# Two chunk threads in the RG-LRU part of a streaming-encoder layer, with temporaries of their own

## The chip, the cores and the metric

One Trainium2 chip, all 8 cores. Each core computes one of the 8 batch entries on its own; nothing passes between cores. The metric is the device time of the slowest core in microseconds, the median of several runs.

## The reference

One layer: an adaLN-modulated RMSNorm, an input projection, then two groups of heads side by side, an output projection, and a gated ConvFFN. The part that matters here is the RG-LRU group (sequence 2048, 512 channels):

```python
splits = [D_RNN, 2 * D_RNN, 2 * D_RNN + D_ATT, 2 * D_RNN + 2 * D_ATT]
...
    xc = causal_dwconv(xr, conv_w, conv_b)          # 4 taps along the sequence
    xb = xc.reshape(bsz, seq, RNN_BLOCKS, RNN_BLOCK_W)
    r = jax.nn.sigmoid(jnp.einsum('bsnc,ncd->bsnd', xb, wa).reshape(bsz, seq, D_RNN) + ba)
    i = jax.nn.sigmoid(jnp.einsum('bsnc,ncd->bsnd', xb, wx).reshape(bsz, seq, D_RNN) + bx)
    log_a = RG_C * r.astype(jnp.float32) * jax.nn.log_sigmoid(lam.astype(jnp.float32))
    a = jnp.exp(log_a)
    mult = jnp.sqrt(-jnp.expm1(2.0 * log_a))
    bterm = mult * (i * xc).astype(jnp.float32)
    ...
    _, h = lax.associative_scan(combine, (a, bterm), axis=1)     # h[t] = a[t] h[t-1] + b[t]
    return h.astype(xr.dtype) * jax.nn.gelu(gr)
```

The other group is chunked attention over q, k, v. The five slices xr, gr, q, k, v come from one input projection.

## The kernel before

Everything is kept with channels on the 128 partitions and the sequence along the free dimension. A small scheduler (`sch.op`) collects each engine's instructions in the order in which the Python code emits them, and adds the semaphore waits that follow from the reads and writes of named buffers (`Buf`). An engine runs its list in that order. A buffer is tracked as a whole: `b_q[mc]` stands for all 2048 columns of a block, so that the four evictions into it wait for one another.

The stretch around the change is a merge of two generators. `ga` is `rglru_all()`: four blocks of 128 channels (`j`), each in two chunks of 1024 columns (`hf`), eight chunks one after the other. `gb` is `inproj_rest()`: 16 units each of gr (with a GELU written out as square, multiply, tanh, multiply), q, k and v, then eight modulation pieces, then attention. A unit is eight matmuls into one of the PSUM banks 0 to 2 in turn, and an eviction, on ACT for even units and on DVE for odd ones. One round emits one step of `ga`, then two units of `gb`:

```python
        while not (da and db):
...
                    next(ga)
...
                for _ in range(2):
...
                        next(gb)
```

A chunk has four steps: (1) the conv, its first term on ACT and three more on DVE, into `t_acc` and then `t_xcb`; (2) two gate matmul groups, `wabd` into banks 4 and 5 and `wxbd` into banks 6 and 7, tanh of both into `t_A` and `t_C`, and two exponentials into `t_B` and `t_A`; (3) the product into `t_C`, the square root in `t_B`, the second product, the scan into `t_D`, and the copy of its last column as carry; (4) the product into `gg`, which holds the GELU of gr. So 8 chunks take 32 rounds, beside which exactly the 64 units of gr, q, k and v are emitted.

The weights come in pieces of 1024 KB through a ring of three slots (`wring`), issued on POOL's queue when the piece three before has been used. Behind the five w_in pieces come eight ada_w pieces for the modulation. All PE work is in `mm_group` (L314), ACT's in `act` (L295), DVE's mostly in `stt` (L307), `tt` (L298) and `ts` (L302).

Of the kernel before, what the change touches and what calls it, by code (L numbers as in the profile page):

```python
# [5 lines left out]
F32 = mybir.dt.float32  # L6
BF16 = mybir.dt.bfloat16
ALU = mybir.AluOpType
AF = mybir.ActivationFunctionType

S = 2048
D = 1024
# [94 lines left out]
def build_program(debug=False, stop_at=None):  # L107
    nc = bass.Bass("TRN2", target_bir_lowering=False)
    sch = Sched()

    def din(name, shape):
        return nc.dram_tensor(name, list(shape), F32, kind="ExternalInput").ap()
# [9 lines left out]
    cw = din("cw", [128, 16])  # L122
    cb = din("cb", [128, 4])
# [28 lines left out]
    def alloc(name, shape, dt, at=None):  # L152
        nbytes = int(np.prod(shape[1:])) * (4 if dt == F32 else 2)
        if at is None:
            at = off[0]
            off[0] += (nbytes + 31) // 32 * 32
            assert off[0] <= SB_END, (name, off[0])
        return nc.alloc_sbuf_tensor_at(name, list(shape), dt, offset=at)
# [5 lines left out]
    def pslot(name, n):  # L164
        PC[name] = (pc[0], n)
        pc[0] += n
        assert pc[0] <= 576
        return prm[:, PC[name][0]:PC[name][0] + n]
# [9 lines left out]
    p_cw = pslot("cw", 16)  # L178
    p_cb = pslot("cb", 4)
    p_ba = pslot("ba", 4)  # L180
    p_bx = pslot("bx", 4)
    p_lam = pslot("lam", 4)
    p_cl = pslot("cl", 4)
    p_cl2 = pslot("cl2", 4)
# [3 lines left out]
    p_carry = pslot("carry", 4)  # L188
# [3 lines left out]
    b_prm = {k: Buf("prm_" + k) for k in PC}  # L192
# [6 lines left out]
    wabd = alloc("wabd", [128, 512], BF16)  # L199
    wxbd = alloc("wxbd", [128, 512], BF16)  # L200
    b_wabd, b_wxbd = Buf("wabd"), Buf("wxbd")
# [7 lines left out]
    xrp = alloc("xrp", [128, 4, 2056], BF16, at=XR0)  # L209
    gg = alloc("gg", [128, 4, 2048], BF16, at=XR0 + 16448)  # L210
# [5 lines left out]
    b_xr = [Buf("xr%d" % i) for i in range(4)]  # L216
    b_gg = [Buf("gg%d" % i) for i in range(4)]
# [7 lines left out]
    b_v = [Buf("v%d" % i) for i in range(16)]  # L225
    TMP0 = off[0]
    t_acc = alloc("t_acc", [128, 1024], F32)
    t_xcb = alloc("t_xcb", [128, 1024], BF16)
    t_A = alloc("t_A", [128, 1024], F32)
    t_B = [alloc("t_B%d" % i, [128, 1024], F32) for i in range(2)]  # L230
    t_C = alloc("t_C", [128, 1024], F32)
    t_D = alloc("t_D", [128, 1024], F32)
    b_acc, b_xcb, b_A, b_C, b_D = Buf("acc"), Buf("xcb"), Buf("A"), Buf("C"), Buf("D")
    b_B = [Buf("B0"), Buf("B1")]
    rstd = alloc("rstd", [128, 2048], F32, at=TMP0)
    sqb = [alloc("sqb%d" % i, [128, 2048], BF16, at=TMP0 + 8192 + 4096 * i) for i in range(2)]
    b_rstd = Buf("rstd")
    b_sq = [Buf("sq0"), Buf("sq1")]
# [5 lines left out]
    b_et = [Buf("et0"), Buf("et1")]  # L244
    gt = [alloc("gt%d" % i, [128, 512], F32) for i in range(2)]
    b_gt = [Buf("gt0"), Buf("gt1")]
    rden = alloc("rden", [128, 512], F32)
    b_rden = Buf("rden")
    STAGEA_END = off[0]

    off[0] = STAGE0
# [25 lines left out]
    psum = nc.alloc_psum_tensor("psum", [128, 4096], F32)  # L277
    b_bank = [Buf("bank%d" % i) for i in range(8)]

    def bank(i, n=512, c0=0):  # L280
        return psum[:, i * 512 + c0:i * 512 + c0 + n]
# [7 lines left out]
    def act(out, in_, func, reads, writes, bias=None, scale=None):  # L289
        kw = {}  # L290
        if bias is not None:
            kw["bias"] = bias
        if scale is not None:
            kw["scale"] = scale
        return sch.op("act", lambda h, o=out, i=in_, f=func, kw=kw: h.activation(o, i, f, **kw), reads=reads, writes=writes)  # L295

    def tt(eng, out, a, b, op, reads, writes):
        return sch.op(eng, lambda h, o=out, a=a, b=b, op=op: h.tensor_tensor(o, a, b, op), reads=reads, writes=writes)  # L298
# [7 lines left out]
    def stt(eng, out, a, s, b, op0, op1, reads, writes):  # L306
        return sch.op(eng, lambda h, o=out, a=a, s=s, b=b, op0=op0, op1=op1: h.scalar_tensor_tensor(o, a, s, b, op0, op1),  # L307
                      reads=reads, writes=writes)

    def mm_group(mms, reads, writes):  # L310
        def fn(h, mms=mms):
            ins = None
            for (o, l, r, st, sp_) in mms:
                ins = h.matmul(o, l, r, start=st, stop=sp_)  # L314
            return ins
        return sch.op("pe", fn, reads=reads, writes=writes)
# [17 lines left out]
    def _chk(name):  # L334
        if stop_at == name:
            raise _Stop()

    try:
# [100 lines left out]

        _chk('p1')  # L440
        sch.alias(b_xr + b_gg + b_q + b_k, b_x)
        sch.alias([b_acc, b_xcb, b_A, b_C, b_D] + b_B, b_sq + [b_rstd] + b_et)
        for j in range(4):
            sch.op("dve", lambda h, j=j: h.memset(xrp[:, j, 0:8], 0.0), writes=[b_xr[j]])

# [60 lines left out]
                    inproj_fm(piece, mc, t)  # L506

        _chk('p2a')
        def rglru_chunk(j):
            for hf in range(2):  # L510
                c0 = hf * 1024
                act(t_acc[:], xrp[:, j, 8 + c0:8 + c0 + 1024], AF.Identity, [b_xr[j], b_prm["cw"], b_prm["cb"]], [b_acc],
                    bias=p_cb[:, j:j + 1], scale=p_cw[:, j * 4 + 3:j * 4 + 4])
                for k in range(3):
                    src = xrp[:, j, 5 + k + c0:5 + k + c0 + 1024]
                    if k < 2:
                        stt("dve", t_acc[:], src, p_cw[:, j * 4 + k:j * 4 + k + 1], t_acc[:], ALU.mult, ALU.add,
                            [b_xr[j], b_prm["cw"], b_acc], [b_acc])
                    else:
                        stt("dve", t_xcb[:], src, p_cw[:, j * 4 + k:j * 4 + k + 1], t_acc[:], ALU.mult, ALU.add,  # L520
                            [b_xr[j], b_prm["cw"], b_acc], [b_xcb])
                yield
                mm_group([(bank(4 + t), wabd[:, j * 128:(j + 1) * 128], t_xcb[:, t * 512:(t + 1) * 512], True, True) for t in range(2)],
                         [b_wabd, b_xcb], [b_bank[4], b_bank[5]])
                mm_group([(bank(6 + t), wxbd[:, j * 128:(j + 1) * 128], t_xcb[:, t * 512:(t + 1) * 512], True, True) for t in range(2)],
                         [b_wxbd, b_xcb], [b_bank[6], b_bank[7]])
                act(t_A[:], psum[:, 2048:3072], AF.Tanh, [b_bank[4], b_bank[5], b_prm["ba"]], [b_A], bias=p_ba[:, j:j + 1], scale=0.5)
                act(t_C[:], psum[:, 3072:4096], AF.Tanh, [b_bank[6], b_bank[7], b_prm["bx"]], [b_C], bias=p_bx[:, j:j + 1], scale=0.5)
                act(t_B[hf][:], t_A[:], AF.Exp, [b_A, b_prm["cl2"]], [b_B[hf]], bias=p_cl2[:, j:j + 1], scale=p_cl2[:, j:j + 1])
                act(t_A[:], t_A[:], AF.Exp, [b_A, b_prm["cl"]], [b_A], bias=p_cl[:, j:j + 1], scale=p_cl[:, j:j + 1])  # L530
                yield
                stt("dve", t_C[:], t_C[:], 1.0, t_xcb[:], ALU.add, ALU.mult, [b_C, b_xcb], [b_C])
                act(t_B[hf][:], t_B[hf][:], AF.Sqrt, [b_B[hf]], [b_B[hf]], bias=1.0 / 16, scale=-1.0 / 16)
                tt("dve", t_C[:], t_C[:], t_B[hf][:], ALU.mult, [b_C, b_B[hf]], [b_C])
                sch.op("dve", lambda h, j=j: h.tensor_tensor_scan(t_D[:], t_A[:], t_C[:], p_carry[:, j:j + 1], ALU.mult, ALU.add),  # L535
                       reads=[b_A, b_C, b_prm["carry"]], writes=[b_D])
                sch.op("dve", lambda h, j=j: h.tensor_copy(p_carry[:, j:j + 1], t_D[:, 1023:1024]), reads=[b_D], writes=[b_prm["carry"]])
                yield
                tt("dve", gg[:, j, c0:c0 + 1024], gg[:, j, c0:c0 + 1024], t_D[:], ALU.mult, [b_gg[j], b_D], [b_gg[j]])
                yield  # L540

        TR = {0: (0, 1), 1: (0, 3), 2: (0, 5), 3: (0, 7), 4: (0, 7), 5: (2, 7), 6: (4, 7), 7: (6, 7)}
        pi = [0]
# [66 lines left out]
        def inproj_rest():  # L610
# [15 lines left out]
                mod_piece(i)  # L626
                yield
            yield from attention()

        def rglru_all():  # L630
            for j in range(4):
                yield from rglru_chunk(j)

        ga, gb = rglru_all(), inproj_rest()
        da = db = False
        while not (da and db):
# [189 lines left out]
        for hf in range(2):  # L826
            h2h = h2b[hf]
            bh2 = b_h2[hf]
            for f in range(NFC):
                for part in range(2):  # L830
# [7 lines left out]
                    for t in range(2):  # L838
                        for kc in range(8):
# [16 lines left out]
                           reads=[b_halo[1 - hf]], writes=[bhz[0]])  # L856
# [150 lines left out]
```

How the kernel before makes its waits and increments, by code:

```python
            def body(h, ops=ops, e=e):  # L918
                for waits, fn, dma in ops:
                    for s_, c_ in waits:
                        h.wait_ge(sems[s_], c_)
                    if fn is None:
                        continue
                    ins = fn(h)
                    if dma is not None:
                        ins.then_inc(sems[dma], 16)
                    else:
                        ins.then_inc(sems[e], 1)
```

## Time and profile before

| | |
|---|---|
| median of 3 runs | 1170.13 us (1169.94 to 1232.74) |
| profiled execution, its own time | 1169.52 us |
| span of its slowest core (core 3) | 1167.9 us; the 8 cores 1159.2 to 1167.9 |
| mean granted TensorE clock, core 3 | 0.911 |
| busy in the span | PE 859.6 us (74%), DVE 604.6 (52%), ACT 478.2 (41%), POOL 283.2 (24%) |
| ACT_TABLE_LOAD | 25, mean 1283 ns |

Times below are microseconds from the start of the span of core 3. PE is TensorE's matmuls, DVE VectorE, ACT ScalarE, POOL GpSimd. The granted clock is a share of full speed, 1.00 for 2.4 GHz and 0.50 for 1.2 GHz. In brackets behind an instruction stands how long its engine sat idle before it, and whose end ended that. Busy shares over the whole span mix stages with different limits, so the stretch is read by itself.

### The profile page before, as it was taken

What the parts mean: (1) busy time and instruction counts of PE and PEld (TensorE: products, weight loads), DVE (VectorE), ACT (ScalarE), POOL (GpSimd) and SP (SyncE); (2) the same over time, 40 slices, a digit from 0 to 9 for tenths busy, and PEclk for the clock granted to TensorE, in tenths of its full rate; (3) what the DMA queues carried; (4) which work ended last, traced back from release to release, by engine and by line L of the source; (5) the groups of instructions that cost most, each with busy time, mean ns of one, the idle gap of its engine ahead of it and who ended that gap; (6) DMA issues with size and microseconds to landing.
All of it is one profiled execution on the core that took longest, in us unless ns stands there. A gap on an engine that the chain in (4) does not pass through costs nothing.

```text
span 1167.9 us, 13334 instructions; the slowest of 8 cores (1159.2 to 1167.9 us)
## 1 busy us (share of the span) xinstructions
PE 859.6 (74%) x4416; PEld 362.9 (31%) x4416; DVE 604.6 (52%) x746; ACT 478.2 (41%) x660; POOL 283.2 (24%) x225
## 2 busy tenths in 40 slices
PE   0519567776418889797279999799699964876992
PEld 0204222332213333243034444344244421332441
DVE  0062566657202554422468898633668696693114
ACT  1462545564305656321455555312256643331112
POOL 0100000000110000002026655521235585563211
PEclk9999887999758999899589999899899998987997
DMA  9980502202594000001947778789948579633763
GB/s 169 267 118 1 82 0 37 36 0 36 67 157 66 1 1 1 1 1 30 185 69 76 72 73 84 76 142 144 151 41 81 69 149 201 65 36 34 74 68 144
DMA packets 168435, 90.70 MB, mean 78 GB/s; under 512 B 140336, under 2 KB 161200, under 8 KB 167344
## 3 DMA queue, kind: packets, MB, share of 16 engines
q0 software_dynamic: 158576, 56.14, 44.4%
q1 hardware_dynamic: 9792, 33.71, 9.8%
q8 instruction: 37, 0.61, 0.2%
q14 instruction: 30, 0.25, 0.1%
HBM read 137.58 MB, written 8.39 MB: 125 GB/s over the span
## 4 chain that ended last, share of the span: by engine, by line
PE 50%; DVE 18%; DMA 15%; ACT 8%; issue 6%; DVEq 1%; POOL 1%; SPq 0%; ACTq 0%; POOLq 0%
PE psum L314 50%; DVE cacc L307 7%; DMA wring<-ada_w 6%; DMA uring<-w_up 2%; DMA x2h<-xT 2%; DVE t_acc L307 2%; DMA ntmp<-xT 2%; DVE t_D L535 2%; DMA dring<-w_down 2%; ACT pbuf L295 1%; DVE xfull L307 1%; ACT L295 1%; DMA xfull<-xT 1%; DVE gt L307 1%; DVE ntmp L307 1%
## 5 line engine op out<-in xcount | busy, mean ns | idle before, releaser
L314 PE MATMUL psum<-h2h,uring 128*128 128x512 bf16 x1408 | 315.8, 386 | 54.3 <-DVE cacc L307 20.3
L307 DVE SCALAR_TENSOR_TENSOR cacc<-psum,prm,cacc 128x1022 f32<-128x1022 f32 x176 | 227.2, 1291 | 60.9 <-ACT cacc L295 45.2
L314 PEld LDWEIGHTS psum<-h2h,uring 128*128 128x128 bf16 x1408 | 138.7, 99 | 230.5 <-issue 72.9
L314 PE MATMUL psum<-hy,wring 128*128 128x512 bf16 x640 | 159.8, 403 | 48.5 <-ACT hy L295 21.3
L314 PE MATMUL psum<-gbuf,dring 128*128 128x512 bf16 x704 | 163.2, 393 | 29.3 <-POOL gbuf L298 17.5
L287 POOL DMA_DIRECT2D uring<-w_up x88 | 80.1, 913 | 287.3 <-issue 202.0
L298 POOL TENSOR_TENSOR gbuf<-cacc,cacc 128x1024 bf16<-128x1024 f32 x44 | 103.6, 2354 | 117.2 <-DVE prm L855 93.5
L314 PEld LDWEIGHTS psum<-gbuf,dring 128*128 128x128 bf16 x704 | 70.2, 100 | 120.3 <-issue 43.7
L314 PEld LDWEIGHTS psum<-hy,wring 128*128 128x128 bf16 x640 | 64.7, 103 | 137.6 <-issue 73.7
L295 ACT ACTIVATE cacc<-psum,prm 128x1024 f32<-128x1024 f32 x88 | 106.1, 1206 | 0.0
L295 ACT ACTIVATE pbuf<-psum 128x1024 bf16<-128x1024 f32 (+1 forms) x112 | 77.3, 704 | 52.2 <-PE psum L314 50.7
L592 DVE RECIPROCAL rden<-psum 128x512 f32<-128x512 f32 x16 | 53.7, 3358 | 70.3 <-PE psum L314 70.3
L307 DVE SCALAR_TENSOR_TENSOR x2h<-psum,prm,x2h 128x512 f32<-128x512 f32 x32 | 24.0, 751 | 119.2 <-PE psum L314 119.2
L307 DVE SCALAR_TENSOR_TENSOR cacc<-prm,cacc 128x2 f32<-128x2 f32 x176 | 72.1, 410 | 9.2
L295 ACT ACTIVATE prm<-psum 128x2 f32<-128x2 f32 x176 | 22.2, 170 | 129.1 <-PE psum L314 115.5
L295 ACT ACT_TABLE_LOAD x25 | 32.1, 1283 | 92.7 <-PE psum L314 73.7
L295 ACT ACTIVATE cacc<-cacc 128x1024 f32<-128x1024 f32 x44 | 46.5, 1058 | 49.4 <-DVE prm L855 27.4
L287 POOL DMA_DIRECT2D dring<-w_down x48 | 41.4, 877 | 104.1 <-PE psum L314 104.1
L295 ACT ACTIVATE sq<-x2h 128x1024 bf16<-128x1024 f32 x24 | 25.2, 1053 | 101.3 <-DVE x2h L307 79.8
L314 PE MATMUL psum<-Etab,ident_bf 128*128 128x512 bf16 (+1 forms) x224 | 51.0, 310 | 0.0
L314 PE MATMUL psum<-c_bf,wring 128*128 128x1 bf16 x384 | 11.9, 165 | 49.5 <-DMA wring<-ada_w 46.5
L314 PE MATMUL psum<-pbuf,vt 128*64 128x512 bf16 (+1 forms) x224 | 37.1, 323 | 13.8 <-ACT pbuf L295 12.1
(86 smaller groups left out, 785.2 us busy)
## 6 DMA issues: line engine op xcount, KB each, us to landing
uring<-w_up POOLq DMA_DIRECT2D x88, 256.0 KB, 5.5
wring<-ada_w POOLq DMA_DIRECT2D x12, 1024.0 KB, 18.3
xfull<-xT SPq DMA_DIRECT2D x8, 1024.0 KB, 14.8
x2h<-xT SPq DMA_DIRECT2D x16, 512.0 KB, 10.4
dring<-w_down POOLq DMA_DIRECT2D x32, 256.0 KB, 5.9
ntmp<-xT SPq DMA_DIRECT2D x16, 512.0 KB, 5.9
outT<-x2h SPq DMA_DIRECT2D x16, 512.0 KB, 3.8
wring<-w_in POOLq DMA_DIRECT2D x5, 1024.0 KB, 17.9
```

The lines of the kernel that those rows point to most:

```text
L287: return sch.op("pool", lambda h, o=out, i=in_: h.dma_start(out=o, in_=i), reads=reads, writes=writes, dma=sem)
L295: return sch.op("act", lambda h, o=out, i=in_, f=func, kw=kw: h.activation(o, i, f, **kw), reads=reads, writes=writes)
L298: return sch.op(eng, lambda h, o=out, a=a, b=b, op=op: h.tensor_tensor(o, a, b, op), reads=reads, writes=writes)
L307: return sch.op(eng, lambda h, o=out, a=a, s=s, b=b, op0=op0, op1=op1: h.scalar_tensor_tensor(o, a, s, b, op0, op1), reads=reads, writes=w ...
L314: ins = h.matmul(o, l, r, start=st, stop=sp_)
L535: sch.op("dve", lambda h, j=j: h.tensor_tensor_scan(t_D[:], t_A[:], t_C[:], p_carry[:, j:j + 1], ALU.mult, ALU.add), reads=[b_A, b_C, b_pr ...
L592: sch.op("dve", lambda h, db_=db_: h.reciprocal(rden[:], bank(db_)), reads=[b_bank[db_]], writes=[b_rden])
```

## The change

The eight chunks are no longer done one after the other. Thread 0 takes blocks j = 0 and 1, thread 1 takes j = 2 and 3, and the two advance together through four stages `st`, each stage one chunk of each thread. `t_xcb`, `t_A`, `t_C` and `t_D` get a second copy; `t_B`, which had two copies by `hf`, is now indexed by thread; `t_acc` stays single. Each thread has two PSUM banks (4 and 5, or 6 and 7), used first for the `wabd` gate and then, once tanh has read them, for the `wxbd` gate; before, the two gates had a pair of banks each. A stage has eight steps, so there are again 32 rounds with two units in each: (1, 2) `rg_s1` of thread 0 and 1, the conv and at once the `wabd` gate matmuls; (3) `rg_s2a` of both, tanh and the `wxbd` gate matmuls; (4, 5) `rg_s2` of each, tanh and two exponentials; (6) `rg_s3a` of both, first product and square root; (7, 8) `rg_s3b` of each, second product, scan, carry and product into `gg`. The operations and their sizes are the same.

```diff
-    t_xcb = alloc("t_xcb", [128, 1024], BF16)
-    t_A = alloc("t_A", [128, 1024], F32)
+    t_xcb0 = alloc("t_xcb", [128, 1024], BF16)
+    t_A0 = alloc("t_A", [128, 1024], F32)
...
+    t_xcb2 = [t_xcb0, alloc("t_xcb1", [128, 1024], BF16)]
+    t_A2 = [t_A0, alloc("t_A1", [128, 1024], F32)]
+    t_C2 = [t_C0, alloc("t_C1", [128, 1024], F32)]
+    t_D2 = [t_D0, alloc("t_D1", [128, 1024], F32)]
...
-        def rglru_chunk(j):
...
+        def rg_geo(th, st):
+            return 2 * th + st // 2, st % 2
+        def rg_s1(th, st):
+            j, hf = rg_geo(th, st)
+            c0 = hf * 1024
+            xcb, bx_ = t_xcb2[th], b_xcb2[th]
+            act(t_acc[:], xrp[:, j, 8 + c0:8 + c0 + 1024], AF.Identity, [b_xr[j], b_prm["cw"], b_prm["cb"]], [b_acc],
+                bias=p_cb[:, j:j + 1], scale=p_cw[:, j * 4 + 3:j * 4 + 4])
+            for k in range(3):
+                src = xrp[:, j, 5 + k + c0:5 + k + c0 + 1024]
+                if k < 2:
+                    stt("dve", t_acc[:], src, p_cw[:, j * 4 + k:j * 4 + k + 1], t_acc[:], ALU.mult, ALU.add,
+                        [b_xr[j], b_prm["cw"], b_acc], [b_acc])
+                else:
+                    stt("dve", xcb[:], src, p_cw[:, j * 4 + k:j * 4 + k + 1], t_acc[:], ALU.mult, ALU.add,
+                        [b_xr[j], b_prm["cw"], b_acc], [bx_])
+            gb_ = 4 + 2 * th
+            mm_group([(bank(gb_ + t), wabd[:, j * 128:(j + 1) * 128], xcb[:, t * 512:(t + 1) * 512], True, True) for t in range(2)],
+                     [b_wabd, bx_], [b_bank[gb_], b_bank[gb_ + 1]])
+        def rg_s2a(th, st):
+            j, hf = rg_geo(th, st)
+            gb_ = 4 + 2 * th
+            xcb, bx_ = t_xcb2[th], b_xcb2[th]
+            act(t_A2[th][:], psum[:, gb_ * 512:gb_ * 512 + 1024], AF.Tanh, [b_bank[gb_], b_bank[gb_ + 1], b_prm["ba"]], [b_A2[th]],
+                bias=p_ba[:, j:j + 1], scale=0.5)
+            mm_group([(bank(gb_ + t), wxbd[:, j * 128:(j + 1) * 128], xcb[:, t * 512:(t + 1) * 512], True, True) for t in range(2)],
+                     [b_wxbd, bx_], [b_bank[gb_], b_bank[gb_ + 1]])
+        def rg_s2(th, st):
+            j, hf = rg_geo(th, st)
+            gb_ = 4 + 2 * th
+            A, C, bA, bC = t_A2[th], t_C2[th], b_A2[th], b_C2[th]
+            act(C[:], psum[:, gb_ * 512:gb_ * 512 + 1024], AF.Tanh, [b_bank[gb_], b_bank[gb_ + 1], b_prm["bx"]], [bC], bias=p_bx[:, j:j + 1], scale=0.5)
+            act(t_B[th][:], A[:], AF.Exp, [bA, b_prm["cl2"]], [b_B[th]], bias=p_cl2[:, j:j + 1], scale=p_cl2[:, j:j + 1])
+            act(A[:], A[:], AF.Exp, [bA, b_prm["cl"]], [bA], bias=p_cl[:, j:j + 1], scale=p_cl[:, j:j + 1])
+        def rg_s3a(th, st):
+            stt("dve", t_C2[th][:], t_C2[th][:], 1.0, t_xcb2[th][:], ALU.add, ALU.mult, [b_C2[th], b_xcb2[th]], [b_C2[th]])
+            act(t_B[th][:], t_B[th][:], AF.Sqrt, [b_B[th]], [b_B[th]], bias=1.0 / 16, scale=-1.0 / 16)
+        def rg_s3b(th, st):
+            j, hf = rg_geo(th, st)
+            c0 = hf * 1024
+            A, C, Dd = t_A2[th], t_C2[th], t_D2[th]
+            bA, bC, bD = b_A2[th], b_C2[th], b_D2[th]
+            tt("dve", C[:], C[:], t_B[th][:], ALU.mult, [bC, b_B[th]], [bC])
+            sch.op("dve", lambda h, j=j, Dd=Dd, A=A, C=C: h.tensor_tensor_scan(Dd[:], A[:], C[:], p_carry[:, j:j + 1], ALU.mult, ALU.add),
+                   reads=[bA, bC, b_prm["carry"]], writes=[bD])
+            sch.op("dve", lambda h, j=j, Dd=Dd: h.tensor_copy(p_carry[:, j:j + 1], Dd[:, 1023:1024]), reads=[bD], writes=[b_prm["carry"]])
+            tt("dve", gg[:, j, c0:c0 + 1024], gg[:, j, c0:c0 + 1024], Dd[:], ALU.mult, [b_gg[j], bD], [b_gg[j]])
+        def rglru_all():
+            for st in range(4):
+                for th in range(2):
+                    rg_s1(th, st)
+                    yield
+                for th in range(2):
+                    rg_s2a(th, st)
                 yield
...
+                for th in range(2):
+                    rg_s2(th, st)
+                    yield
+                for th in range(2):
+                    rg_s3a(th, st)
                 yield
...
+                for th in range(2):
+                    rg_s3b(th, st)
+                    yield
...
-        def rglru_all():
-            for j in range(4):
-                yield from rglru_chunk(j)
```

## Rows read from the trace of the kernel before

**Rows 1.** Windows: length; busy of PE, PEld, DVE, ACT, POOL; clock, DMA share, GB/s.
```profile
226.80:267.60 40.80, 30.14 (x137) 12.80 (x136) 24.95 (x24) 22.82 (x24) 0.87 (x1) 1.00 0.17 26
304.30:352.00 47.70, 7.71 (x259) 7.31 (x256) 4.36 (x12) 0.00 (x0) 6.99 (x8) 0.54 1.04 142
```

**Rows 2.** Chain of waits in order of time, 116 to 268 us: start, duration, what.
```profile
116.30 1.28 DVE t_acc L307
...
186.51 1.29 DVE t_acc L307
...
209.16 1.29 DVE t_xcb L307
...
218.94 1.07 ACT t_B L295
220.17 1.23 DVE t_C L298
...
226.80 1.29 DVE t_acc L307
...
267.62 1.29 DVE t_acc L307
```

**Rows 3.** Timeline of ACT in one chunk: start, duration, instruction, idle before.
```profile
211.26 1.28 ACT L295 ACT_TABLE_LOAD   x1 [4.13 <-PE psum L314]
212.56 1.12 ACT L295 ACTIVATE t_A<-psum,prm 128x1024 f32<-128x1024 f32 x1
213.57 1.11 ACT L295 ACTIVATE t_C<-psum,prm 128x1024 f32<-128x1024 f32 x1
...
215.90 1.24 ACT L295 ACTIVATE t_A<-t_A,prm 128x1024 f32<-128x1024 f32 x1
217.05 0.58 ACT L295 ACTIVATE qs<-psum 128x512 bf16<-128x512 f32 x1
```

**Rows 4.** Timeline of DVE: first and last of 16 memsets; then the same chunk.
```profile
190.53 0.11 DVE L607 MEMSET Etab<- 64x64 bf16 x1
...
193.82 0.11 DVE L608 MEMSET Etab<- 64x64 bf16 x1
...
206.38 2.67 DVE L307 SCALAR_TENSOR_TENSOR t_acc<-xrp,prm,t_acc 128x1024 f32<-128x1024 bf16 x2 [0.25 <-ACT t_acc L295]
...
217.80 0.69 DVE L302 TENSOR_SCALAR qs<-psum 128x512 bf16<-128x512 f32 x1 [6.76 <-ACT qs L295]
218.41 1.22 DVE L307 SCALAR_TENSOR_TENSOR t_C<-t_C,t_xcb 128x1024 f32<-128x1024 f32 x1
...
224.74 1.22 DVE L298 TENSOR_TENSOR gg<-gg,t_D 128x1024 bf16<-128x1024 bf16 x1
```

**Rows 5.** Timeline of PE in the same chunk.
```profile
210.59 0.59 PE L314 MATMUL psum<-t_xcb,wabd 128*128 128x512 bf16 x2 [2.42 <-DVE t_xcb L307]
...
211.45 5.34 PE L314 MATMUL psum<-hy,wring 128*128 128x512 bf16 x24
```

**Rows 6.** Windows of PE around idle stretches; PE busy (matmuls), granted clock.
```profile
186.00:189.00 3.00, 0.00 (x0) 1.00 1.11 136
190.70:195.80 5.10, 5.08 (x13) 0.50 0.38 62
196.00:208.10 12.10, 12.10 (x56) 1.00 0.00 1
208.20:210.60 2.40, 0.01 (x1) 1.00 0.00 0
```

**Rows 7.** Timeline of two GELU units: first square, last tanh, last product.
```profile
129.46 0.58 ACT L295 ACTIVATE gt<-psum 128x512 f32<-128x512 f32 x1
...
133.17 0.63 ACT L295 ACTIVATE gt<-gt 128x512 f32<-128x512 f32 x1 [1.07 <-DVE gt L307]
133.97 0.69 DVE L307 SCALAR_TENSOR_TENSOR gg<-gt,psum 128x512 bf16<-128x512 f32 x1 [0.90 <-ACT gt L295]
```

**Rows 8.** Timeline of PE at the end of the in-projection, and in the modulation.
```profile
299.01 5.34 PE L314 MATMUL psum<-wring,hy 128*128 128x512 bf16 x24 [0.98 <-ACT vt L295]
...
316.65 0.99 PE L314 MATMUL psum<-c_bf,wring 128*128 128x1 bf16 x32 [7.64 <-DMA wring<-ada_w]
```

More of the change, by code:

```diff
@@ L227, in build_program @@
     t_acc = alloc("t_acc", [128, 1024], F32)
-    t_xcb = alloc("t_xcb", [128, 1024], BF16)
-    t_A = alloc("t_A", [128, 1024], F32)
+    t_xcb0 = alloc("t_xcb", [128, 1024], BF16)
+    t_A0 = alloc("t_A", [128, 1024], F32)
     t_B = [alloc("t_B%d" % i, [128, 1024], F32) for i in range(2)]
-    t_C = alloc("t_C", [128, 1024], F32)
-    t_D = alloc("t_D", [128, 1024], F32)
-    b_acc, b_xcb, b_A, b_C, b_D = Buf("acc"), Buf("xcb"), Buf("A"), Buf("C"), Buf("D")
+    t_C0 = alloc("t_C", [128, 1024], F32)
+    t_D0 = alloc("t_D", [128, 1024], F32)
+    b_acc = Buf("acc")
     b_B = [Buf("B0"), Buf("B1")]
+    b_xcb2 = [Buf("xcb0"), Buf("xcb1")]
+    b_A2 = [Buf("A0"), Buf("A1")]
+    b_C2 = [Buf("C0"), Buf("C1")]
+    b_D2 = [Buf("D0"), Buf("D1")]
     rstd = alloc("rstd", [128, 2048], F32, at=TMP0)
@@ L441, in build_program @@
         sch.alias(b_xr + b_gg + b_q + b_k, b_x)
-        sch.alias([b_acc, b_xcb, b_A, b_C, b_D] + b_B, b_sq + [b_rstd] + b_et)
+        sch.alias([b_acc, b_xcb2[0], b_A2[0], b_C2[0], b_D2[0]] + b_B, b_sq + [b_rstd] + b_et)
         for j in range(4):
@@ L508, in build_program @@
         _chk('p2a')
-        def rglru_chunk(j):
[L510 to L521, printed above, removed]
-                yield
[L523 to L530, printed above, removed]
-                yield
[L532 to L540, printed above, removed]
```

## The prediction, made before the changed kernel ran

> **What bounds the kernel now.** I read the windows by stage first, to see which engine fills the stretch the change touches [rows 1]. In it, from 116.3 to 304.3 us, none does: in the third pair of chunks (40.8 us) PE is busy 30.1, DVE 25.0, ACT 22.8 us. Then the chain of waits, to see what sets the pace instead [rows 2]: it runs through one chunk's own operations in order (conv on DVE, gates on PE, four activations and a square root on ACT, product, scan and gate product on DVE, the next conv) and never leaves them. Pairs of chunks therefore start their first conv at 116.30, 186.51, 226.80 and 267.62, so a pair takes 70.2 us beside the GELU pieces and 40.3 and 40.8 us beside q and k. The last one runs from 267.62 to the end of the last v matmul at 299.01 + 5.34 = 304.35, 36.7 us [rows 2, 8]. Last, what follows: PE waits there for ada_w transfers, with the DMA engines full (share 1.04) [rows 1, 8]. Those transfers reuse the ring slot that the v matmuls release, so every microsecond by which the last v matmul moves, moves the end. The stretch to replay is 116.30 to 304.35: 188.05 us.
>
> **The change, part by part.** It keeps 32 rounds of two in-projection units (eight matmuls and an eviction each; u0 to u15 per pair of chunks), and all arithmetic. What it alters is the order in the queues. Each engine takes its instructions in emission order, and an instruction that waits holds all behind it; [rows 4] shows that: DVE stands 6.76 us before an eviction that waits for ACT's, and the t_C product behind it starts only at 218.41, though ACT had written t_C by 214.7 [rows 3].
>
> Prices. Conv: 2.67 + 1.28 with their gap 4.06 us; eviction on DVE 0.69; t_C product 1.22; tail of a chunk from 220.17 to 224.74 + 1.22 = 5.8 with one eviction in it [rows 2, 4]. Table load 1.28, tanh 1.12 (pitch 1.01), tanh-exp-exp block from 213.57 to 217.14 = 3.6, square root 1.07, eviction on ACT 0.58 [rows 2, 3]. One gate matmul pair 0.43 of pitch (two pairs ahead of the units starting at 211.45), a unit 1.73 of pitch (24 matmuls in 5.34, the last one's drain left off), 1.89 to its end [rows 5]. Hand-overs 0.1 to 0.15.
>
> Steady pair, zero at conv of thread 0 on DVE, full clock:
> First stretch, to 17.2. The conv ends at 4.06. Now the gate matmul follows it in the same round, ahead of u0 and u1, where before those two units stood between; so PE runs it at 4.2, u0 and u1 until 8.3. This is an added wait: u0 and u1 are queued behind it. ACT's first conv term of thread 1 sits behind u0's eviction, and also needs t_acc, which the threads share. DVE's conv of thread 1 sits behind u1's eviction, so it runs from 9.0 to 13.0. PE idles from 8.3 to 13.2, as u2 and u3 are queued behind thread 1's gate matmul; they end at 17.2.
> Second stretch, to 20.2. Both gates of a thread now share two banks, so the second gate matmul waits for the first tanh. ACT has u2's eviction (to 16.2), a table load and two tanhs (to 19.6); the second gate matmuls are at 18.8 and 19.8, and u4, queued behind, at 20.2.
> Third, to 35.6. u4 to u9 run at PE's pace to 30.75. DVE has had nothing but evictions: the t_C products stand behind u9's eviction, which goes after u8's on ACT (30.9). u9's is done at 31.7, the products at 34.2, ACT's load and two square roots at 34.3, u10's eviction 34.8, u11's on DVE 35.6.
> Fourth: two tails with an eviction each, 11.3, to 46.9. PE ends u15 at 41.1, but the next conv waits for DVE.
> So a steady pair takes 46.9 us, against 40.8: what ran beside the units before is now split into a PE part and a DVE part that take turns.
>
> First pair, beside GELU. A unit pair holds ACT 4.34 us and DVE until 5.20 [rows 7]; those, too, stand in the queues between the threads. Along the chain: conv and first unit 6.6, unit pair with a load 6.8, conv and unit 6.6, unit pair 4.3, two tanhs, gate and unit 4.6, unit pair 4.3, block 3.5, unit pair 4.3, block 3.5, unit pair 4.3, load and square roots 3.4, unit pair with a load 6.4, tail 5.1, unit pair 4.4, tail 5.1, unit pair 4.4: 77.6 against 70.2.
>
> The clock. After PE's idle stretch that began just before 186 the granted clock was 0.50 from 190.7 to 195.8, full again after; an idle 2.4 us at 208.2 left it at full speed [rows 6]. Lower level for 5.1 us costs half of it, 2.5 us. The new pair has two longer idle stretches (9.4 us around the next conv, 4.9 us at conv of thread 1), and after each the units are on the path: two units and their gate matmul at the lower level would last about 7.5 us, so nearly all of a low stretch falls on them, and I take 2.25 of the 2.5 us each: 4.5 us per pair. The third, broken wait (17.2 to 20.2) is nearest to the 2.4 us row: nothing. Bounds for a pair: 0 if none falls, 3 x 2.5 = 7.6 if all do.
>
> Sum: 77.6 + 2 x 46.9 + 41.1 (the last pair counts to u15) = 212.5 at full clock, + 4 x 4.5 = 230.5, less 188.05: **+42.5 us** (24.5 without the clock, 54.9 at the upper bound). The profiled execution took 1169.5 us around its span of 1167.9, 0.6 below the median, which I neglect: 1169.5 + 42.5 = 1212.
>
> Costs taken as nothing. The new buffers are alone at their addresses and bring no wait. The 16 table memsets on DVE come behind thread 0's conv of the second pair, under u0 and u1 (190.53 to 193.93, 3.4 us, in the idle time up to u1's eviction [rows 4]); without that cover 3.4. POOL's queue: w_in and ada_w issues keep their order and wait for the same units. The last pair leaves 5.8 us of DVE work behind the last v matmul (41.1 to 46.9), and the modulation sum behind it holds up the next piece's matmul and its ring slot; the slot frees some 7 us after the v matmul. The transfers ahead of it keep the DMA busy until then, since the first one waited for landed at 316.65, 12.3 us past 304.35 [rows 8]; if they don't, it costs 1 to 2 us. Table loads: pairing the square roots removes 8 loads. Those on the path are left out of the replay already.
>
> The Trainium skill weighs for the change here: "ScalarE: Activation LUTs", section "Table sets: the hidden batching unit", says to batch activations by table set, with about 2.66 us for a switch. The row has 1.28 us, the next activation starting 0.02 after it; by the page's price 8 switches would be some 21 us (an estimate), and the time 1148.
>
> **Rivals.**
> *The threads do overlap.* Then a pair costs PE's own 16 x 1.73 + 4 x 0.43 = 29.4 us instead of 40.8; three pairs give 34 us back, the GELU pair nothing: 1135. For it: no engine is full [rows 1], and what a thread needs lies in its own buffers. Against it: the evictions of u1, u9 and u11 stand ahead of the other thread's work. It decides there: if DVE begins t_C products before PE has done u9, the overlap is real.
> *Only the table loads count*, and order costs nothing: 8 x 1.28 = 10.3 us off, 1159. This is the batching rule's own result at the trace's price. Against it: removing loads shortens a chain which is then cut by queueing in other places.
> *Same order, no fall of the clock*: +24.5, 1194; for it the row of 2.4 us, against it the row at 0.50, nearer in length.
> *More falls of the clock*, in the tanh wait also: 1224.
> *The change doesn't interleave what it says*: t_acc stays single, and all queues are shared. That is how the forecast comes about, not a separate case.
>
> **How the numbers follow.** Forecast 1212 (1202 to 1218): 0.58. No fall of the clock, 1194 (1187 to 1201): 0.15. More falls, 1224: 0.10. Loads only, 1159: 0.07. Overlap, 1135: 0.10. The range 1188 to 1225 takes in the clock's bounds and leaves out the two gains and some of the edges, 0.2. Within 2% (what a measurement tells from no change) is 1146.7 to 1193.5: the loads case and about half of the 1194 case, 0.15; faster 0.10; slower 0.75.
>
> **What would show it.** Right: pairs of first convs some 51 us apart in the q and k pieces and 82 beside GELU; DVE's t_C products beginning only after u9; PE idle about 9 and 5 us per pair with granted clock 0.50 behind; last v matmul near 347; everything later as long as before. Wrong: pairs under 40 us, or conv of thread 1 beginning before u1 is evicted, or an ada_w stretch longer than 47 us, which would mean that the tails reach the transfers.

## The result, and the profile after

The changed kernel takes 1209.6 us (median of 10 runs) against 1170.1 us for the kernel before (median of 6): 3.3% slower, ratio 1.0334 with a 95% interval of 1.0303 to 1.0364, about 39 us. Executions in which the cores of one die ran longer than the others, at a lower clock, are left out of all times and ratios here and below. The profiled execution took 1212.91 us; its slowest core is core 4, with a span of 1211.4 us.

The windows of core 4, for the third pair of chunks and for the stretch behind the in-projection (the columns of [rows 1]):

```profile
248.50:298.20 49.70, 33.27 (x136) 13.87 (x136) 24.71 (x25) 20.11 (x22) 0.87 (x1) 0.88 0.14 22
343.50:389.60 46.10, 7.70 (x257) 7.29 (x253) 5.86 (x12) 0.00 (x0) 7.00 (x8) 0.55 1.06 144
```

The third pair takes 49.70 us instead of 40.80 [rows 1], with DVE as busy as before (24.71 against 24.95 us) and ACT less (20.11 against 22.82, table loads gone). Nothing was added to any engine: PE's 3 us more are the same number of matmuls at a lower clock. The pair is longer because the engines take turns. The ada_w stretch is no longer than before.

The chain of waits of core 4, where the first and the second pair of chunks start their first conv:

```profile
115.78 1.29 DVE t_acc L315
...
198.89 1.30 DVE t_acc L315
```

The timeline of DVE over the third pair (zero of the replay is 248.54):

```profile
248.54 2.68 DVE L315 SCALAR_TENSOR_TENSOR t_acc<-xrp,prm,t_acc 128x1024 f32<-128x1024 bf16 x2
...
258.66 0.69 DVE L496 CAST ks<-psum 128x512 bf16<-128x512 f32 x1 [6.06 <-ACT t_acc L303]
259.27 2.67 DVE L315 SCALAR_TENSOR_TENSOR t_acc<-xrp,prm,t_acc 128x1024 f32<-128x1024 bf16 x2
...
282.65 0.69 DVE L496 CAST ks<-psum 128x512 bf16<-128x512 f32 x1 [2.77 <-PE psum L322]
283.26 2.35 DVE L315 SCALAR_TENSOR_TENSOR t_C<-t_C,t_xcb 128x1024 f32<-128x1024 f32 x2
286.45 0.69 DVE L496 CAST ks<-psum 128x512 bf16<-128x512 f32 x1 [0.84 <-ACT ks L303]
287.06 1.22 DVE L306 TENSOR_TENSOR t_C<-t_C,t_B 128x1024 f32<-128x1024 f32 x1
...
298.21 2.68 DVE L315 SCALAR_TENSOR_TENSOR t_acc<-xrp,prm,t_acc 128x1024 f32<-128x1024 bf16 x2
```

Where [rows 2] has pairs 70.2, 40.3 and 40.8 us apart, these are 83.1 (115.78 to 198.89), 49.65 and 49.67 us. Between the two convs DVE stands 6.06 us before an eviction, u1's; the two first products into t_C start at 283.26, right behind u9's eviction, 34.7 us into the pair. The name in the bracket, ACT's t_acc, is the first conv term of thread 1, which ended at 258.65 but is nothing that this eviction reads; u1's matmuls ended at 258.56 (next fence), 0.10 us before it began, and that is what the eviction waited for.

The timeline of PE over the same pair, and at the end of the in-projection:

```profile
252.75 1.01 PE L322 MATMUL psum<-t_xcb,wabd 128*128 128x512 bf16 x2 [9.54 <-DVE t_xcb L315]
253.56 5.00 PE L322 MATMUL psum<-hy,wring 128*128 128x512 bf16 x16
263.47 1.01 PE L322 MATMUL psum<-t_xcb,wabd 128*128 128x512 bf16 x2 [4.92 <-DVE t_xcb L315]
264.27 4.76 PE L322 MATMUL psum<-hy,wring 128*128 128x512 bf16 x16
270.58 0.59 PE L322 MATMUL psum<-t_xcb,wxbd 128*128 128x512 bf16 x2 [1.54 <-ACT t_A L303]
271.58 0.59 PE L322 MATMUL psum<-t_xcb,wxbd 128*128 128x512 bf16 x2 [0.41 <-ACT t_A L303]
272.01 20.88 PE L322 MATMUL psum<-hy,wring 128*128 128x512 bf16 x96
...
322.60 20.88 PE L322 MATMUL psum<-wring,hy 128*128 128x512 bf16 x96
...
355.50 0.99 PE L322 MATMUL psum<-c_bf,wring 128*128 128x1 bf16 x32 [5.66 <-DMA wring<-ada_w]
```

Before a chunk's gate matmul PE used to wait 2.42 us [rows 5]; now it waits 9.54 us for thread 0's conv and 4.92 us for thread 1's. The last v matmul ends at 322.60 + 20.88 = 343.48, where [rows 8] has 304.35.

The windows of PE around those two waits (columns as in [rows 6]):

```profile
248.00:252.70 4.70, 0.00 (x0) 0.50 0.87 144
252.80:256.30 3.50, 3.50 (x9) 0.50 0.00 0
...
263.50:266.50 3.00, 3.00 (x8) 0.50 0.03 5
268.20:292.00 23.80, 21.85 (x101) 1.00 0.00 1
```

After either wait the granted clock is 0.50, and 16 matmuls take 5.00 and 4.76 us.

### The profile page after: what moved, and what is told of

Read it like the earlier page. It is cut to its first block, busy times and chain, and to the rows that moved or that the text cites. A ratio compares the mean times of both kernels' runs of the same rounds, so it can differ in the third digit from the quotient of the medians.

```text
span 1211.4 us, 13285 instructions; the slowest of 8 cores (1185.8 to 1211.4 us)
## 1 busy us (share of the span) xinstructions
PE 889.4 (73%) x4416; PEld 369.9 (31%) x4416; DVE 602.5 (50%) x746; ACT 466.8 (39%) x652; POOL 283.3 (23%) x225
## 3 DMA queue, kind: packets, MB, share of 16 engines
q0 software_dynamic: 158576, 56.14, 42.5%
## 4 chain that ended last, share of the span: by engine, by line
PE 54%; DVE 18%; DMA 12%; ACT 8%; issue 6%; DVEq 1%; POOL 1%; SPq 0%; ACTq 0%; POOLq 0%
PE psum L322 54%; DVE cacc L315 7%; DMA wring<-ada_w 6%; DVE t_acc L315 2%; DMA wabd<-wa_bd 2%; DMA x2h<-xT 2%; DMA uring<-w_up 2%; DVE t_D L565 2%; DMA ntmp<-xT 2%; ACT pbuf L303 1%; DVE xfull L315 1%; ACT gt L303 1%; DVE gt L315 1%; DVE ntmp L315 1%; ACT L303 1%
## 5 line engine op out<-in xcount | busy, mean ns | idle before, releaser
L322 PE MATMUL psum<-gbuf,dring 128*128 128x512 bf16 x704 | 178.0, 419 | 25.1 <-POOL gbuf L306 15.1
L322 PE MATMUL psum<-hy,wring 128*128 128x512 bf16 x640 | 163.5, 412 | 37.6 <-ACT hy L303 22.0
L322 PEld LDWEIGHTS psum<-gbuf,dring 128*128 128x128 bf16 x704 | 73.8, 105 | 127.2 <-issue 90.1
L295 POOL DMA_DIRECT2D wring<-ada_w x12 | 10.7, 896 | 184.6 <-PE psum L322 183.7
L322 PE MATMUL psum<-t_xcb,wabd 128*128 128x512 bf16 x16 | 7.7, 580 | 61.4 <-DVE t_xcb L315 48.3
```

The costliest lines, as they stand in the source:

```text
L295: return sch.op("pool", lambda h, o=out, i=in_: h.dma_start(out=o, in_=i), reads=reads, writes=writes, dma=sem)
```

## The experiments

All start from the changed kernel, but for the last, which starts from the kernel before. Each ratio is to the kernel before, from runs on the same chip.

**The changed kernel again**, as the reference for its variants.

> The changed kernel itself, as the reference for its variants on one chip: 1205 to 1215 us; pairs of chunks 83, 49.7 and 49.7 us apart.

1211.10 us, ratio 1.0357 (1.0305 to 1.0409). On its slowest core the pairs take 83.9, 49.8 and 49.7 us (third conv taps at 118.61, 202.49, 252.31 and 302.04).

**The new buffers with the old order.** The eight chunks one after the other in the four steps of before, their buffers taken by turns:

```diff
...
+            xcb, bx_ = t_xcb2[hf], b_xcb2[hf]
+            A, C, Dd, B = t_A2[hf], t_C2[hf], t_D2[hf], t_B[hf]
...
```

> The kernel before in its own order, with the two copies of the temporaries that the change adds, taken by turns from chunk to chunk. Theory (order alone makes the loss): as the kernel before, ratio 1.00, starts of chunks 20.4 us apart. Rival (the buffers or their addresses cost or gain something): a ratio clear of 1.00 by more than 0.005.

1171.31 us, ratio 0.9989 (0.9970 to 1.0008), with third conv taps 20.4 us apart (209.63, 230.04, 250.44). The buffers cost nothing, and without another order they bring nothing.

**The first gate matmul one round later.**

`rg_s1` keeps the conv, and its gate matmul goes into a step of its own, `rg_wa`:

```diff
...
-                for th in range(2):
-                    rg_s1(th, st)
-                    yield
+                rg_s1(0, st)
+                yield
+                rg_wa(0, st)
+                rg_s1(1, st)
+                yield
+                rg_wa(1, st)
```

> Only the place of the first gate matmul is put back: it is emitted one round after its conv, so that two units stand between, as in the kernel before. Theory (in-order queues: PE has to wait for the conv with the units queued behind): u0 and u1 run while DVE does the conv, a steady pair falls from the 49.7 us of the changed kernel to about 40 to 41, the first pair from 83 to about 76, one idle stretch of PE per pair is left; time 1170 to 1180 us. Rival (the two banks shared by both gates, or the single t_acc, make the loss): a pair stays above 47 us, time over 1200.

1167.82 us, ratio 0.9993 (0.9968 to 1.0018), 2 us under the expected range: with this one step put back, the whole loss is gone. PE's timeline on its slowest core, in the same part of the third pair:

```profile
231.91 1.01 PE L322 MATMUL psum<-t_xcb,wabd 128*128 128x512 bf16 x2 [5.84 <-DVE t_xcb L315]
232.72 6.18 PE L322 MATMUL psum<-hy,wring 128*128 128x512 bf16 x16
238.74 0.59 PE L322 MATMUL psum<-t_xcb,wabd 128*128 128x512 bf16 x2
```

Thread 1's gate matmul now follows the units without a wait (4.92 us in the changed kernel). The timeline of DVE has the convs:

```profile
227.70 2.68 DVE L315 SCALAR_TENSOR_TENSOR t_acc<-xrp,prm,t_acc 128x1024 f32<-128x1024 bf16 x2
...
233.20 2.67 DVE L315 SCALAR_TENSOR_TENSOR t_acc<-xrp,prm,t_acc 128x1024 f32<-128x1024 bf16 x2 [0.83 <-ACT t_acc L303]
...
267.33 2.68 DVE L315 SCALAR_TENSOR_TENSOR t_acc<-xrp,prm,t_acc 128x1024 f32<-128x1024 bf16 x2
```

Those of the two threads start 5.5 us apart instead of 10.73, and the third pair takes 39.6 us (227.70 to 267.33) instead of 49.7. The first pair takes 72.5 us, where 76 was expected. One wait of PE per pair is left, 5.84 us, again with a slow start behind it.

**The second gate matmul later.** It goes from the step of the first tanh into the next steps, `rg_s2`, so that two or four units stand between:

```diff
         def rg_s2(th, st):
...
+            mm_group([(bank(gb_ + t), wxbd[:, j * 128:(j + 1) * 128], xcb[:, t * 512:(t + 1) * 512], True, True) for t in range(2)],
+                     [b_wxbd, bx_], [b_bank[gb_], b_bank[gb_ + 1]])
```

> Only the second gate matmuls move: out of the step with the first tanh, one and two rounds later, so that PE doesn't wait for the tanhs with u4 queued behind. Theory by the replay: u4 starts 3 us earlier, but half of it is lost again, as ACT's evictions and the second tanh then come later; 1.4 us off per pair, time 1203 to 1207. Rival (the wait for the shared banks is worth its full 3 us in each of four pairs): 1197. Rival (banks are the main cause): under 1185.

1197.05 us, ratio 1.0225 (1.0188 to 1.0263), 13 to 14 us less than the changed kernel; the replay gave less than half of that. The steady pairs did as expected: starts of the third conv tap are 48.14 and 47.87 us apart on its slowest core (197.52, 245.66, 293.53), 1.5 and 1.8 us under the changed kernel. The rest lies at the two ends, which I had put at 1.4 us as well. The first pair takes 78.6 us (118.92 to 197.52) instead of 83.1. In the last pair nothing of DVE's counts, only PE's u15, so that the 3 us come through whole, with 0.6 us more (third tap of thread 0 to the end of u15: 293.53 to 332.44, 38.9 us, against 300.99 to 343.48, 42.5, in the changed kernel); PE's timeline there:

```profile
306.22 8.09 PE L322 MATMUL psum<-wring,hy 128*128 128x512 bf16 x32
314.14 0.59 PE L322 MATMUL psum<-t_xcb,wxbd 128*128 128x512 bf16 x2
314.57 3.62 PE L322 MATMUL psum<-wring,hy 128*128 128x512 bf16 x16
318.03 0.59 PE L322 MATMUL psum<-t_xcb,wxbd 128*128 128x512 bf16 x2
318.46 13.98 PE L322 MATMUL psum<-wring,hy 128*128 128x512 bf16 x64
```

Neither second gate matmul waits. Sharing the two banks costs about a third of the loss, as a wait with units behind it; it isn't the main cause. Some of that third is the clock: in the first pair of the changed kernel the clock falls in the wait that is gone here (below), and in the last pair the 16 matmuls behind the first gate take 4.74 us here and 5.76 there.

**The first product earlier.**

The product goes from `rg_s3a` into `rg_s2`:

```diff
         def rg_s2(th, st):
...
+            stt("dve", t_C2[th][:], t_C2[th][:], 1.0, t_xcb2[th][:], ALU.add, ALU.mult, [b_C2[th], b_xcb2[th]], [b_C2[th]])
             act(t_B[th][:], A[:], AF.Exp, [bA, b_prm["cl2"]], [b_B[th]], bias=p_cl2[:, j:j + 1], scale=p_cl2[:, j:j + 1])
...
         def rg_s3a(th, st):
-            stt("dve", t_C2[th][:], t_C2[th][:], 1.0, t_xcb2[th][:], ALU.add, ALU.mult, [b_C2[th], b_xcb2[th]], [b_C2[th]])
```

> Only the first product into t_C moves: emitted right after the tanh that feeds it, two to three rounds earlier, ahead of the evictions of u7 and u9 on DVE. Theory by the replay: the tail then still waits for u11's eviction, which waits for u10's on ACT behind the two square roots, so next to nothing, 0 to 1.5 us per pair, time 1204 to 1210. Rival (the two products behind u9 are themselves on the path, as the prediction's third stretch lists them): 2.4 us per pair, time 1199.

1209.76 us, ratio 1.0334 (1.0295 to 1.0372): nothing. In its third pair the first tail begins 38.5 us behind the conv (250.25 to 288.75), as in the changed kernel (248.54 to 287.06). DVE's stand behind u9's eviction is not on the path; the bracket at 286.45 above ([0.84 <-ACT ks]) shows what is, u11's eviction waiting for u10's on ACT.

**PE's two long waits filled.** Ahead of each first gate matmul, 32 or 14 matmuls into bank 3, which holds nothing then:

```diff
+            n_ = 14 if (th == 1) == (st > 0) else 32
+            mm_group([(bank(MODB), ones_bf[:], hy[:, 0, 0:512], True, True) for _ in range(n_)], [b_ones, b_h[0]], [b_bank[MODB]])
```

> The changed kernel with matmuls on data already in place, into an unused bank, in PE's two long idle stretches ahead of the first gate matmul: 32 matmuls (6.9 us) where PE stood about 9 us, 14 (3.0 us) where it stood about 5 us. They compute nothing that is read. Theory: the granted clock stays 1.00 in the stretch, a steady pair falls from 49.7 to the 46.9 us of the replay at full clock, time 1196 to 1201. Rival (the fall of the clock costs what the prediction took, 4.5 us per pair): 45.2 us per pair, 1191. Rival (units at the lower clock are hidden behind DVE and ACT): no change, 1209.

1203.62 us, ratio 1.0269 (1.0225 to 1.0313), some 3 us above the expected range; the interval touches that of the changed kernel's ten runs, so the median alone doesn't settle it. The profiled execution, at 1196.07 us the fastest of five, tells more; PE's timeline in the third pair:

```profile
250.13 0.59 PE L322 MATMUL psum<-t_xcb,wabd 128*128 128x512 bf16 x2 [2.63 <-DVE t_xcb L315]
250.56 3.62 PE L322 MATMUL psum<-hy,wring 128*128 128x512 bf16 x16
254.01 3.19 PE L322 MATMUL psum<-hy,ones_bf 128*128 128x512 bf16 x14
259.08 0.59 PE L322 MATMUL psum<-t_xcb,wabd 128*128 128x512 bf16 x2 [1.89 <-DVE t_xcb L315]
259.51 3.62 PE L322 MATMUL psum<-hy,wring 128*128 128x512 bf16 x16
...
265.68 1.01 PE L322 MATMUL psum<-t_xcb,wxbd 128*128 128x512 bf16 x2 [0.41 <-ACT t_A L303]
266.48 22.16 PE L322 MATMUL psum<-hy,wring 128*128 128x512 bf16 x96
```

The units behind both gate matmuls run at full clock, 3.62 us instead of 5.00 and 4.76. The clock falls once in this pair at another place, in the tanh wait (0.64 granted from 266.50 to 270.00; the 96 matmuls take 22.16 instead of 20.88 us, 1.3 us). The pair takes 48.05 us (third taps at 248.69 and 296.74); less 1.3 that is 46.75, against the replay's 46.9 at full clock. So the clock accounts for some 3 us of this pair, not 4.5. Over the four pairs this trace is 10.6 us shorter than that of the changed kernel (217.1 instead of 227.7 us), though some starts in its first two pairs are still slow; that is over a quarter of the loss, in this execution.

**A second t_acc.**

```diff
...
+    t_acc2 = [t_acc0, alloc("t_acc1", [128, 1024], F32)]
...
+            t_acc, b_acc = t_acc2[th], b_acc2[th]
```

> The changed kernel with a second t_acc, one per thread (t_D goes back to a single copy to make room; its two uses follow one another on DVE anyway). Theory: thread 1's first conv term stands behind u0's eviction on ACT in any case, so nothing changes: 1207 to 1211. Rival (the one t_acc left single keeps the threads apart): conv of thread 1 follows that of thread 0 at once, 4 to 5 us less per pair, 1190.

1214.09 us, ratio 1.0354 (1.0327 to 1.0381), 3 us above the expected range: nothing gained. In this order thread 1's conv term stands behind u0's eviction anyway; in the third pair of its trace the convs of the two threads start 10.75 us apart (249.12, 259.87), where the changed kernel has 10.73.

**Three edits and the second t_acc together.** Late first gate, late second gate, early product:

> Late first gate, late second gate, early product and a second t_acc together, the two threads kept. Theory by the replay: conv of thread 1 then follows conv of thread 0 at once, PE waits little, a steady pair is about 38 us, set by the two tails at the end of it during which PE runs out of banks; time 1158 to 1166, a little under the kernel before. Rival (once the waits are gone the threads overlap to PE's pace of 29.4 us a pair): 1135. Rival (two threads in step cost more than one whatever the order): 1180 or more.

1165.34 us, ratio 0.9940 (0.9906 to 0.9973), within the expected range; the profiled execution took 1161.39. Two threads in step can be a little faster than one, far from PE's pace: third taps are 40.6 and 38.7 us apart (187.68, 228.25, 266.97), a little above the expected 38.

**Chunks staggered by half.** One chunk after the other, but eight rounds for each and a new one every four (`old` is the chunk before, `root` the square root, `prod` the first product, `scan` the second with the scan, `acc` and `tap` the conv):

```diff
...
+                if old:
+                    old["root"]()
+                    old["prod"]()
+                if new:
+                    new["tap"](0)
+                yield
+                if new:
+                    new["tap"](1)
+                    new["tap"](2)
+                yield
+                if new:
+                    new["gates"]()
+                    new["tanhs"]()
+                if old:
+                    old["scan"]()
+                yield
+                if new:
+                    new["exps"]()
+                if n + 1 < 8:
+                    ch[n + 1]["acc"]()
+                if old:
+                    old["out"]()
+                yield
...
```

> The same operations and buffers, but chunks one after the other, each started four rounds after the last and allowed eight rounds, so that the second half of a chunk (square root, products, scan) stands in the same rounds as the conv and gates of the next, and every hand-over between engines has at least one round of units in between. Theory: what costs is a hand-over with units queued behind it in the same round; here there is none, a pair falls to 32 to 35 us, the pair beside GELU to 60 to 65; time 1130 to 1150. Rival (the square root's two table loads per chunk and the evictions fill ACT and DVE): no better than 1165.

1146.23 us (median of three executions, 1133.27 to 1147.75), ratio 0.9748 (0.9694 to 0.9802): faster than both kernels. The windows of PE from 200 to 265 us on two of its cores:

```profile
core 3: us, PE busy (x), PEclk, DMA share, GB/s
200.00:265.00 65.00, 63.88 (x294) 1.00 0.24 33
...
core 6: us, PE busy (x), PEclk, DMA share, GB/s
200.00:265.00 65.00, 65.00 (x249) 0.81 0.25 33
```

PE hardly stops. The pair beside GELU takes 58.2 us (third taps of core 3 at 123.69 and 181.87), where 60 to 65 was expected. On core 3 the next takes 30.3 us (198.77 to 229.09), nearly the pace of PE's own 29.4 us that the overlap rival named. On core 6, the slowest, it takes 35.7 us (200.07 to 235.77), as its clock is lower; 32 to 35 was expected, and neither core is inside.

**The kernel before with the early gate alone.** One chunk at a time, but both gate matmuls in the conv's round:

```diff
                             [b_xr[j], b_prm["cw"], b_acc], [b_xcb])
-                yield
                 mm_group([(bank(4 + t), wabd[:, j * 128:(j + 1) * 128], t_xcb[:, t * 512:(t + 1) * 512], True, True) for t in range(2)],
...
                          [b_wxbd, b_xcb], [b_bank[6], b_bank[7]])
+                yield
```

> The kernel before with one step of the change alone: the gate matmuls are emitted in the conv's round, ahead of u0 and u1, everything else as it was, one chunk after the other. Theory by the same replay: u0 and u1 run after the conv instead of beside it, their evictions on ACT and DVE stand ahead of the first tanh and of the first product, and a chunk takes 23.0 us instead of 20.4 beside q, k and v, about 4 us more beside GELU; time 1188 to 1197. Rival (the place of the gate matmul only hurts where a second thread's conv stands behind the same units): a chunk stays at 20.4 to 21 us, 1170 to 1176.

1207.60 us, ratio 1.0295 (1.0270 to 1.0319): the one moved line makes nearly the whole loss, without a second thread. It is 10 us above the expected range. A chunk takes 24.6 to 25.7 us in the k and v pieces (the chain of waits has the conv starts at 245.54, 270.12, 295.84 and 320.55). That is more than the 23.0 expected, since I had left the clock out of it. PE's timeline:

```profile
249.75 1.01 PE L314 MATMUL psum<-t_xcb,wabd 128*128 128x512 bf16 x2 [7.89 <-DVE t_xcb L307]
250.56 1.06 PE L314 MATMUL psum<-t_xcb,wxbd 128*128 128x512 bf16 x2
251.41 9.39 PE L314 MATMUL psum<-hy,wring 128*128 128x512 bf16 x40
```

PE waits 7.89 us for the conv, and starts slowly: from 249.75 to 251.41 is 1.66 us for what takes 0.86 at full clock [rows 5], and 40 matmuls take 9.39 instead of some 8.8 us. That is 1.4 of the 1.6 us missing at 24.6.

## Why the prediction was right

**The path.** Forecast and measured points of the third pair, from the conv of thread 0, the forecast at full clock:

| | forecast | measured |
|---|---|---|
| first gate matmul of thread 0 | 4.2 | 252.75 - 248.54 = 4.2 |
| u1 ends | 8.3 | 258.56 - 248.54 = 10.0 |
| conv of thread 1 | 9.0 | 259.27 - 248.54 = 10.7 |
| u4 starts | 20.2 | 272.01 - 248.54 = 23.5 |
| first tail begins | 35.6 | 287.06 - 248.54 = 38.5 |
| u15 ends | 41.1 | 272.01 + 20.88 - 248.54 = 44.4 |
| next conv of thread 0 | 46.9 | 298.21 - 248.54 = 49.7 |

After u4 the distance stays near 3 us. It arises where the two slow starts lie. The time of the whole was forecast at 1212 us and is 1209.6.

**The sum.** First pair 83.1 us, forecast 82.1 with the clock. Steady pairs 49.65 and 49.67, forecast 51.4. Last pair 298.21 to 343.48 = 45.3, forecast 45.6. Together 227.7 against 230.5 us, so that the stretch is 39.65 us longer than before; 42.5 was forecast. PE's idle stretch at the next conv, put at 9.4 us, would be 10.0 by the forecast's own points (46.9 + 4.2 - 41.1); it measured 9.54, and the sum doesn't use it.

**The term that was mis-sized is the clock**: 4.5 us per pair. In the third pair it is 49.67 - 46.9 = 2.8 us, since a good part of u1 and u3 already runs at full clock (0.99 from 256.30 to 259.30); in the last it is 45.3 - 41.1 = 4.2 us. In the second it is some 4 us, but there a table load of 1.28 us that the replay has is missing: ACT goes from its eviction at 219.15 straight to tanh at 219.64, as no square root stood between. That the second and the third pair came out alike is chance.

**One fall of the clock was put at nothing and cost something.** This is the third wait, for the first tanh. In the third pair the clock stays full behind it (268.20 to 292.00 above). In the first pair PE stands there longer; PE's timeline and windows:

```profile
145.21 1.91 PE L322 MATMUL psum<-t_xcb,wxbd 128*128 128x512 bf16 x4 [3.53 <-ACT t_A L303]
146.92 8.86 PE L322 MATMUL psum<-hy,wring 128*128 128x512 bf16 x32
...
145.20:149.00 3.80, 3.79 (x9) 0.50 0.00 0
```

At the pitch of the 96 matmuls in 20.88 us, 32 would take some 7.1 us. So three starts were slow in the first pair up to u4, where the forecast had two, and its 82.1 us against 83.1 is so near partly by luck.

**One reading of the kernel before was too narrow.** The prediction says that its chain of waits never leaves a chunk's own operations. It also runs through units and their evictions; the same chain, among the lines of [rows 2]:

```profile
210.59 6.22 PE psum L314 x28
217.05 0.58 ACT qs L295
...
224.13 0.70 DVE qs L302
```

The 28 matmuls are four of the gates and 24 of units. The replay prices units and evictions, so its sum doesn't rest on that sentence.

**The third stretch gave weight to a wrong wait.** The prediction has two strands there that end together, the t_C products behind u9's eviction (34.2) and the square roots (34.3), and it made u9 one of three evictions that decide. With the products moved away from it the time stays. The point of time was right all the same, since the path runs along the other strand, over u8's eviction, the square roots and u10's on ACT.

**Its places were not of equal weight.** It counted the first gate, the shared banks and the products as parts of one sum. The late first gate alone gives 0.9993, the late second gate 1.0225; the two gains, 3.4 and 1.1 points, come to more than the loss of 3.3. I take it that each changes what the next waits for; no run shows that by itself. The early gates alone, in the kernel before, give 1.0295.

**What else was taken as nothing** held: the buffers (0.9989), the memsets (202.92 to 206.32, ahead of 3.62 us that DVE stands idle up to u1's eviction), and the tails behind the last v matmul. The first ada_w wait ended at 355.50, 12.0 us past 343.48 as before (12.3), and from 343.48 to the end of the last modulation matmul at 388.61 + 0.99 it is 46.1 us instead of 47.7. The rest of core 4, 821.8 us, is 5.9 us longer than core 3's 815.9 before, with the granted clock at 0.90 there; the other cores of the same execution have 0.91 to 0.93 there, and core 3 before 0.92. No run shows why, and I don't put it down to the change.

**Rivals.** Overlap to PE's pace is possible, but not with this order: staggered chunks come near it on core 3. The loads: ACT has 652 instructions instead of 660, so the 8 table loads did go; but the late first gate, with the same 8 loads fewer, is at 0.9993 of before, so that the 10 us don't appear as time. Whether they were gained and lost again at another place, no run tells. The batching rule of the Trainium skill, "ScalarE: Activation LUTs", section "Table sets: the hidden batching unit", shows in ACT's busy time here (466.8 instead of 478.2 us), not in the time of the kernel. No fall of the clock: refuted by the windows at 0.50. More falls, in the tanh wait also: so in the first pair, not in the other three, whose 96 matmuls take 20.88 us.

## What to carry to other kernels

Ask of every hand-over between engines what is queued behind the waiting instruction. A gate matmul emitted right behind its conv, ahead of independent units, turned those units' time into idle time of PE, and second buffers didn't help. Two threads that do the same step at the same time need the same engine at the same time, which is how I read that three edits gained no more than 0.6%; a shift by half a period, with a round of other work in each hand-over, took the same operations near PE's own pace. An in-order replay from the rows of one period gave this time to 3 us in 230, helped by errors of a few us that partly cancelled, and needs a term for what the clock does after each new wait.

## What the runs showed of the hardware that was not expected

In the staggered kernel the four cores of die 1 (4 to 7) had a granted clock of 0.81 from 200 to 265 us, those of die 0 1.00, all with PE busy for 63.4 us or more of the 65. 0.81 is neither of the two levels; a v matmul took 437 ns on core 6 and 379 on core 3. The last v matmul of core 6 started at 282.6 us, that of core 3 at 268.1. The Trainium skill, "TensorE: Matmul & The Clock Gate", section "Seeing it yourself", states a limit of 13/16 of the clock once three cores of a die run dense matmuls; that fits die 1, and no run here shows why die 0, as dense, was spared. In this execution the lower clock took back part of the gain on die 1: 35.7 instead of 30.3 us for a pair.
